# Start order, decay triangle, q scale and sample-state updates moved in a 2-layer hybrid decoder kernel

## The diff under test

- Beginning: SP loads the gate half of unit 0 (8 tiles, 512 KB), x in quarters (two by SP, two by ACT, which also loads the parameters), then the other half, units 1 and 2. ACT casts the first half, makes `xh`, casts the second half and units 1 and 2, takes the squares itself (they were Pool's) around `split_head` of unit 3, and casts unit 4. DVE makes the low part of the first half, all eight `xl`, then the splits of the rest, 1 and 2, and only then the sums in `acc`. PE takes its sums behind unit 1 and not inside unit 0; the factor is spread in unit 2. The first seven steps of the first `gate_up` split the units of `COLD_AHEAD` (0: none). Pool's six DRAM-to-DRAM copies come behind the first factor.
- Mixer: `rqa` is scaled in slot 46 (`dve_q_scale`); the triangle of chunk 1 is made by ACT in slot 27; `dve_U0(1)` moves from slot 33 to 34; `act_s_soft` from 47 to 48.
- Samples' states: `dve_state(0)` runs in slot 70, `pe_outer(1)` and `dve_state(1)` in slot 72; `dve_state(2)` in branch step 2, `dve_state(3)` between the last `mixl` and the first residual. Head 1 uses banks 4 and 5, so it waits for head 0's states. `pe_onorm` moves behind `pe_o_turn` (slot 73), `dve_o_diag` to slot 74 behind `dve_oa`; `pe_o_spread` writes bank 3 and no longer waits for `oal`.

```diff
+        COLD_AHEAD = (4, 5, 0, 6, 0, 7, 8)
 def pe_gate_up  (cold = L == 0 and ph == 0)
-                wait_unit(L, u0 + f)
+                if first and cold:
+                    nc.tensor.wait_ge(first_tail, 1)
+                else:
+                    wait_unit(L, u0 + f)
...
-                if first:
+                if first and cold:
+                    wait_unit(L, u0)
+                elif first:
                     pe_sums(L, n)
...
-                unit(1 + j, (2 + j) % RING, (u0 + 1 + j) % RING, second=j == 0)
+                if cold and j == 1:
+                    pe_sums(L, n)
+                unit(1 + j, (2 + j) % RING, (u0 + 1 + j) % RING, second=j == int(cold))
 def dve_gate_up
+                if first and cold:
+                    dve_factor(L, n)
+                    split_whole(L, RING, 0)
+                    dve_spread(L, n)
 mixer
         def dve_decay_lhs(L, c):
-            if c:
-                VE.wait_ge(a_conv.sem, a_conv.at(L, "stage", LAST_IN_CRAW))
-                VE.wait_ge(g_mix.sem, g_mix.at(L, "conv", LAST_IN_CRAW))
...
+        def act_decay_lhs(L, c):
+            SE.wait_ge(a_conv.sem, a_conv.at(L, "stage", LAST_IN_CRAW))
+            SE.wait_ge(g_mix.sem, g_mix.at(L, "conv", LAST_IN_CRAW))
+            SE.wait_ge(v_conv.sem, v_conv.at(L, "tap3", 4 * LAST_IN_CRAW + 3))
+            SE.wait_ge(v_ba.sem, v_ba.at(L, "g"))
+            for h in range(H):
+                SE.activation(hs(M[c]["B"], h), con[:, K_LE:K_LE + P], ACT.Copy,
+                              scale=g_[:, 4 * c + h:4 * c + h + 1]).then_inc(a_dn.sem, a_dn.mark("tg", c, h))
...
-            VE.wait_ge(g_mix.sem, g_mix.at(L, "q rsqrt"))
-            VE.tensor_scalar(rqa[:, :], rqa[:, :], HEAD_DIM ** -0.5, None, ALU.mult)
+        def dve_q_scale(L):
+            VE.wait_ge(g_mix.sem, g_mix.at(L, "q rsqrt"))
+            VE.tensor_scalar(rqa[:, :], rqa[:, :], HEAD_DIM ** -0.5, None, ALU.mult)
...
-            return ((banks[4], banks[5]), (banks[2], banks[3]))[h % 2]
+            return ((banks[4], banks[5]), (banks[2], banks[3]))[h == 2]
...
-                if m in (0, 2, 4):
-                    dve_state(L, 1 + m // 2)
+                if m == 2:
+                    dve_state(L, 2)
             dve_mix_tail(L, 7)
             split_half(L, U_AD + 3 + AHEAD, 1)
+            dve_state(L, 3)
 scalar
+            act.dma_start(par_all[:, :], params).then_inc(par_in, 16)
+            for n in (1, 3):
+                act.dma_start(x[:, 2 * n * N:2 * (n + 1) * N], xT[:, 2 * n * N:2 * (n + 1) * N]).then_inc(x_in[n], 16)
+            act.wait_ge(first_loaded, 16)
+            nc.scalar.copy(slot(whi, 0, 0, KT), slot(raw, 0, 0, KT)).then_inc(first_head, 1)
...
+            for u in range(1, RING):
+                act.wait_ge(w_loaded[u], 16)
+                nc.scalar.copy(slot(whi, u), slot(raw, u)).then_inc(w_head.sem, 1)
+            for m in range(KT):
+                if m == 2:
+                    split_head(0, RING, 0, 1)
+                if m >= 2:
+                    act.wait_ge(acc_done.sem, m - 1)
+                nc.scalar.activation(tile_of(sq, m % 2), tile_of(x, m), ACT.Square).then_inc(sq_done.sem, 1)
+            split_head(0, RING + 1, 1, 1)
```

More of the change, by code:

```diff
@@ L449, in finish, with unit @@
                 nc.vector.tensor_tensor(hl_tile(f), t, hh_tile(f).bitcast(F32), ALU.subtract).then_inc(h_ready.sem, 1)
-            def unit(f, j, r, first=False):
+            cold = L == 0 and ph == 0
+            def unit(f, j, r, first=False, u=None):
                 e = ph * FT + f
+                if cold and u is not None:
+                    split = lambda: split_whole(L, u, u % RING) if u else None
+                else:
+                    split = lambda: split_whole(L, u0 + f + AHEAD, (r + AHEAD) % RING)
+                if first and cold:
+                    dve_factor(L, n)
+                    split_whole(L, RING, 0)
+                    dve_spread(L, n)
                 nc.vector.wait_ge(gate_ready.sem, gate_ready.at(L, e + 1))
-                split = lambda: split_whole(L, u0 + f + AHEAD, (r + AHEAD) % RING)
-                if first:
+                if first and not cold:
                     split()
@@ L460, in unit @@
                 nc.vector.tensor_tensor(tile_of(gbuf, j), banks[2 * j][:, 0:N], rs[:, :], ALU.mult).then_inc(glu_g.sem, 1)
-                finish(f, j, (lambda: None) if first else split)
-            unit(0, 1, u0 % RING, True)
-            with nc.vector.Fori(0, FT // RING) as i:
+                finish(f, j, split if cold or not first else lambda: None)
+            unit(0, 1, u0 % RING, True, u=COLD_AHEAD[0])
+            for f in range(1, 2 * RING + 1 if cold else 1):
+                unit(f, (f + 1) % RING, (u0 + f) % RING, u=COLD_AHEAD[f])
+            with nc.vector.Fori(2 if cold else 0, FT // RING) as i:
                 for j in range(RING):
@@ L475, in act_gate_up, with unit @@
             u0 = (U_G1, U_G2)[ph]
-            def unit(f, j, r, use):
+            cold = L == 0 and ph == 0
+            def unit(f, j, r, use, u=None):
                 e = ph * FT + f
-                split_head(L, u0 + f + AHEAD, (r + AHEAD) % RING, use)
+                if cold and u is not None:
+                    if u > RING + 1:
+                        split_head(L, u, u % RING, u // RING)
+                else:
+                    split_head(L, u0 + f + AHEAD, (r + AHEAD) % RING, use)
                 nc.scalar.wait_ge(glu_g.sem, glu_g.at(L, e + 1))
@@ L483, in unit @@
                 nc.scalar.copy(hh_tile(f), tile_of(tbuf, j)).then_inc(glu_hh.sem, 1)
-            unit(0, 1, u0 % RING, (u0 + AHEAD) // RING)
-            with nc.scalar.Fori(0, FT // RING) as i:
+            unit(0, 1, u0 % RING, (u0 + AHEAD) // RING, COLD_AHEAD[0])
+            for f in range(1, 2 * RING + 1 if cold else 1):
+                unit(f, (f + 1) % RING, (u0 + f) % RING, 0, COLD_AHEAD[f])
+            with nc.scalar.Fori(2 if cold else 0, FT // RING) as i:
                 for j in range(RING):
@@ L2041, in dve_slot @@
                 dve_q_rope(L, 1)
+                dve_U0(L, 1)
             if s == 38:
@@ L2216, in pe_mix @@
                 pe_branches(L, m, branch)
-                if m == 1:
-                    pe_outer(L, 1 if branch == "a" else 2)
+                if m == 1 and branch == "d":
+                    pe_outer(L, 2)
             for m in range(2, KT):
```

117 lines of the change are left out of this document (65 added, 52 removed).

## What the kernel has to compute

```python
h = x + 0.5 * swiglu_ffn(rms_norm(x, ffn1_norm), w_gate_up, w_down)      # D_FF 2816
u = rms_norm(h, mix_norm)
aq, ak, av, dn_raw, dn_z, dn_b, dn_a, gate_a, gate_d = split_in(u @ w_in)
# A: q, k per-head rms_norm + rope, sliding window 128 with sinks -> @ w_attn_o
# B: conv(4)+silu, l2-normed q, k; gated delta rule, chunked for the prompt:
#    (I + A) sol = rhs, decay = exp(G_i - G_j) for j <= i; per token for the 8 samples:
S = S * exp(g); pred = k^T S; S = S + outer(k, beta * (v - pred)); o = q^T S
# B ends with rms_norm(o) * silu(z) -> @ w_dn_o
h = h + (sigmoid(gate_a) * br_a + sigmoid(gate_d) * br_d) @ w_out
y = h + 0.5 * swiglu_ffn(rms_norm(h, ffn2_norm), ...)
```

## The kernel as it stood

| | |
|---|---|
| runs (3) | 1340.23 us median, 1338.54 to 1347.33 |
| profiled execution | 1340.04 us, of which span 1338.2 us |
| PE busy | 1301.8 us, 97% of the span, 10536 matmuls |
| DVE busy | 920.2 us, 69% |
| ACT busy | 591.7 us, 44% |
| Pool busy | 48.2 us, 4% |
| mean granted TensorE clock | 0.991 |

### One profiled run, no edit

The page is one execution under the profiler, slowest core; times in us unless marked ns, Lnnn a source line. Parts: engine busy times, 40 slices in busy tenths (PEclk is TensorE's granted clock), DMA queues, the critical chain, the costliest instruction groups (busy, mean ns, idle before and its releaser), DMA issues.

```text
span 1338.2 us, 26362 instructions
## 1 busy us (share of the span) xinstructions
PE 1301.8 (97%) x10536; PEld 1276.3 (95%) x10536; DVE 920.2 (69%) x1629; ACT 591.7 (44%) x817; POOL 48.2 (4%) x65
## 2 busy tenths in 40 slices
PE   6999999999999999999999999999999999999999
PEld 5999999989998899999999999998999989999999
DVE  6777656875667977775577775587746678777756
ACT  3544444543345444444444444453414454444444
POOL 4000000101000000000000000001010000000000
PEclk9999999999999999999999999999969999999999
DMA  8555555412333545555555555642213335455554
GB/s 347 177 186 188 189 188 189 158 66 99 103 126 112 203 160 189 185 170 208 190 197 186 188 182 194 218 151 104 90 44 127 120 117 208 163 189 180 171 205 166
DMA packets 33619, 221.86 MB, mean 166 GB/s; under 512 B 4368, under 2 KB 5712, under 8 KB 8048
## 3 DMA queue, kind: packets, MB, share of 16 engines
q1 hardware_dynamic: 29232, 206.92, 43.9%
q10 hardware_dynamic: 4096, 11.72, 2.3%
q0 software_dynamic: 224, 2.28, 0.4%
HBM read 214.69 MB, written 8.49 MB: 167 GB/s over the span
## 4 chain that ended last, share of the span: by engine, by line
PE 83%; DVE 13%; ACT 2%; issue 1%; POOL 0%; DMA 0%; DVEq 0%; ACTq 0%
PE bank L329 25%; PE bank L331 23%; PE bank L330 23%; DVE wlo L310 4%; PE bank L1039 2%; DVE cv L816 1%; PE bank L970 1%; DVE states L1726 1%; PE bank L1058 1%; ACT whi L305 1%; PE bank L1612 1%; POOL rqa L1401 0%; DVE gt L1798 0%; PE bank L1522 0%; DMA raw<-stream 0%
## 5 line engine op out<-in xcount | busy, mean ns | idle before, releaser
L329 PE MATMUL bank<-xh,whi 128*128 128x264 f32 x2032 | 603.5, 297 | 13.4 <-DVE xl L2434 11.4
L330 PE MATMUL bank<-xl,whi 128*128 128x264 f32 x2032 | 579.9, 285 | 0.0
L331 PE MATMUL bank<-xh,wlo 128*128 128x264 f32 x2032 | 579.3, 285 | 0.0
L310 DVE TENSOR_TENSOR wlo<-raw,whi 128x2048 fp32r<-128x2048 f32 (+2 forms) x248 | 439.9, 1778 | 37.7 <-ACT whi L305 31.9
L329 PEld LDWEIGHTS bank<-xh,whi 128*128 128x128 f32 x2032 | 386.8, 190 | 20.0 <-DVE wlo L310 12.9
L330 PEld LDWEIGHTS bank<-xl,whi 128*128 128x128 f32 x2032 | 387.6, 191 | 0.2
L331 PEld LDWEIGHTS bank<-xh,wlo 128*128 128x128 f32 x2032 | 385.2, 190 | 0.0
L305 ACT CAST whi<-raw 128x2048 fp32r<-128x2048 f32 (+2 forms) x192 | 357.0, 1860 | 20.8 <-PE bank L331 11.1
L329 PE MATMUL bank<-hh,whi 128*128 128x264 f32 x704 | 200.3, 285 | 0.0
L331 PE MATMUL bank<-hh,wlo 128*128 128x264 f32 x704 | 199.9, 284 | 0.0
L330 PE MATMUL bank<-hl,whi 128*128 128x264 f32 x704 | 198.7, 282 | 0.0
(11 more groups left out here) (397 smaller groups left out, 1411.5 us busy)
## 6 DMA issues: line engine op xcount, KB each, us to landing
raw<-stream SPq DMA_DIRECT2D x194, 1024.0 KB, 4.8
states<-states ACTq DMA_DIRECT2D x4, 1024.0 KB, 5.1
out_dns<-states ACTq DMA_DIRECT2D x8, 512.0 KB, 2.7
con<-consts SPq DMA_DIRECT2D x1, 1057.0 KB, 10.2
x<-xT SPq DMA_DIRECT2D x2, 528.0 KB, 6.0
kc<-kct ACTq DMA_DIRECT2D x2, 512.0 KB, 7.2
vc<-vct ACTq DMA_DIRECT2D x2, 512.0 KB, 8.0
out_ks<-kcache POOLq DMA_DIRECT2D x2, 508.0 KB, 3.8
```

The lines of the kernel that those rows point to most:

```text
L310: return nc.vector.tensor_tensor(slot(wlo, r, lo, hi), slot(raw, r, lo, hi), slot(whi, r, lo, hi).bitcast(F32), ALU.subtract)
L329: nc.tensor.matmul(out, wh, mh, start=start, stop=False)
L330: nc.tensor.matmul(out, wh, ml, start=False, stop=False)
L331: return nc.tensor.matmul(out, wl, mh, start=False, stop=stop)
```

## Forecast, written ahead of the run

PE was taken as the bound, busy 1301.8 of 1338.2 us, leaving its idle time and low clock to win. Terms 8.7 + 4.4 + 9.3 + 0.3 + 0 + 1.5 + 1.4 = 25.6 off 1340.04 gave 1314.4 us, range 1306 to 1327.

## Timing with the edit

The kernel now needs 1.5% less time.

| | median us | runs |
|---|---|---|
| before | 1342.43 | 1338.54 to 1347.33, 4 runs |
| after | 1321.70 | 1320.40 to 1324.16, 4 runs |

The ratio is 0.9846, 95% interval 0.9807 to 0.9885. The profiled execution of after took 1321.15 us (span 1319.4), that of before 1340.04: 18.9 us between the two. The forecast was 25.6. By the median the change makes the kernel 1.5% faster.

What follows compares the result with a forecast made beforehand.

Steps and rivals of the forecast that it cites:

- beginning, to unit 3: Start of the kernel: unit 3 starts at 29.8 us instead of 38.47, 8.7 us won; bounds 5.5 and 10.3.
- q scaling, waits: Mixer: scaling q five slots later cuts PE's wait for `m0T`, 2.2 us a layer, 4.4 in all; bounds 3.5 and 5.0.
- long fall behind `m0T`: Layer 2, 980.5 to 1001.0 us: the low clock goes with the `m0T` wait, 9.3 us won; bounds 0 and 9.3.
- triangle on ACT: Before chunk 1's decay product: PE's wait shrinks 0.15 us only, 0.3 in all; bounds -1 and +0.6.
- U0 and softmax: Mixer: `dve_U0(1)` only moves its wait, 0 us; softmax behind weight cast and copy of U wins 1.5 for two layers.
- states and end: End of the mixer: waits for `gt` and `mixl` go, a new `xl` wait costs 1.3; net 0.7 a layer, 1.4 us.
- The splits skipped in two of seven steps let DVE catch up: First gate_up: DVE takes 5.1 us a step with a split, PE 5.8, so unit 3 starts at 29.8 us.
- beginning wins half: Rival: sums wait behind ACT's cast of unit 3, or unit 1 lands late; 4.5 instead of 8.7, 1318.6 us; chance 0.12.
- The first half's landing: Start of the kernel: unit 0's first half lands between 3.2 and 5.7 us, taken as 4.8; PE starts at 7.6.
- The first rise of the clock: Start of the kernel: PE dense at once, clock rises 5.9 us later, at 13.5; 2.95 us lost to it.
- one long fall at `m1B`: Rival: the clock falls at the 2 us wait before chunk 1's decay product instead; 1323.7 us; chance 0.17.
- The third rival: Slower: each wait of 2 us or more lets the clock fall some 20 us; 29.9 lost, 1344.3 us; chance 0.03.

Runs made afterwards that it cites:

- 3: The kernel before with the reworked beginning alone; 1347.56 us, ratio 0.9998.
- 1: The changed kernel with Pool's six DRAM-to-DRAM copies issued behind the whole mix of layer 0, not behind its first factor; 1316.37 us, ratio 0.9786.
- 9: The changed kernel with Pool's copies later, triangles in slot 26 and state 3 in the branches, then q scaling put back in slot 41; 1329.70 us.
- 2: The kernel before with the q scaling alone moved from slot 41 to slot 46; 1327.67 us, ratio 0.9870.
- 12: The changed kernel with three edits undone: triangle on DVE, `dve_U0(1)` in slot 33, softmax in slot 47; 1324.16 us, ratio 0.9850.
- 4: The kernel before with the moves of the states and the end of the mixer alone; 1336.51 us, ratio 0.9945.
- experiment 7: The changed kernel with Pool's copies behind the mix of layer 0, and unit 7 split one step earlier in the first gate_up; 1315.10 us, ratio 0.9762.
- experiment 10: The changed kernel with all four quarters of x on SP's queue, ACT's queue having the parameters alone; 1325.69 us, ratio 0.9858.
- 6: The changed kernel with head 3's state update back in the branches (m = 4) instead of behind the last mix tail; 1320.32 us, ratio 0.9796.

## Review

### Why the prediction was right or wrong

The direction and the range (1306 to 1327) held; the likeliest value, 1314.4, was 7.3 us under the median and 6.8 under the profiled execution. By one of its own signs the forecast was wrong: a window at 0.50 of more than 5 us remains, the 6.8 us behind `m1B` in layer 2. The other sign did not come (unit 3 at 30.7, not after 33). That the total came as near as it did is in part luck: the beginning and the other falls gave 9.3 us less than forecast, and the states, U0 and softmax some 2.9 more. The terms:

| term | forecast | measured | by |
|---|---|---|---|
| beginning, to unit 3 | 8.7 | 7.7 (6.9 alone) | timeline; 3 |
| given back by 60 us | 0 | -3.2 of wait, -1.7 of clock | timeline; 1 |
| q scaling, waits | 4.4 | 3.6 to 4.6 | 9, 2; waits |
| long fall behind `m0T` | 9.3 | 9.3 (10.4 on its leg less 1.0 of softmax and U0) | table; 2, 9 |
| triangle on ACT | 0.3 | 0.4 | waits; 12 |
| U0 and softmax | 0 and 1.5 | 2.1 together | 12 |
| states and end | 1.4 | 3.7 | 4 |
| other clock, outside the beginning | 0 | -3.4 | windows |

- **The step that failed is in the beginning**: "The splits skipped in two of seven steps let DVE catch up". It looked at DVE and PE only, and put what is given back behind unit 3 at nothing. The change also issues Pool's six copies behind Pool's first factor, at 25 us instead of 18, and the loads of ACT's queue behind its cast of unit 4, at 23 us instead of 11, so both fall into the stretch in which unit 6 is loaded. Nothing in the sum counted these DMAs, though their new place was written in the change. Unit 6 took 16.1 us, and 4.9 us of the beginning's 7.7 were gone by 60 us. Experiment 1 gives 2.9 of them back. The end of that stretch, unit 7, is late in part by the written order (1.0, experiment 7). The rival "beginning wins half" (4.5) came nearer to the 2.8 that were left, but for other reasons: PE waited 0.3 us for the sums and 0.2 for a low part before unit 3, and no more. ACT's loads alone did no such harm (experiment 1).
- **The first half's landing** was taken as 4.8 and was 5.8. That a half needs less time than a whole was the error: before, the whole unit was there at 5.70. The Trainium skill's rule on queues that share the DMA engines ("DMA: Bandwidth & Descriptors", "Queues, rings and completion order") had led the forecast to about 5.7 for the half, and that time was right, but experiment 10 took the other queue's x away and the half did not come sooner; by that one profile the rule is not what sets it here. The start at 8.67 follows (7.6 forecast): of the 1.1 us, 1.0 is the landing.
- **The first rise of the clock** was forecast at 13.5 us, by the 5.9 us that PE had run without gaps in before. PE's pace doubles at about 13.0, 4.3 us after it became dense, so this part cost some 2.2 us (half of 4.3) and not the 2.95 of the sum. The windows of after, where the clock column says 1.00 in both:

```profile
9.00:13.00 4.00, 4.00 (x20) 4.00 (x20) 3.58 (x7) 2.90 (x6) 0.00 (x0) 1.00 1.02 429
13.00:17.00 4.00, 3.82 (x31) 3.61 (x31) 2.31 (x2) 3.43 (x3) 0.00 (x0) 1.00 1.01 387
```

- **Scale of q and its fall** were right, mechanism and size, and worth more than told: 20 us against the usual executions of before. By their mean clock (0.982 to 0.987) these have about one long fall more than the profiled one, and experiment 4's profile shows a long fall in both layers; but none of those 34 runs is profiled itself, so this is argued and not shown.
- **The other falls** were left in the rivals as one long fall at `m1B`. In the trace it lasted 6.8 us, not 20, and new stretches of 3.4 us came behind the `wlo` and the `xl` wait. The `xl` wait was forecast (1.3; 1.1 came), but not that so short a wait may be followed by a fall. The third rival, falls at many waits, had the mechanism and too high a price: it took some 20 us for each, and they lasted 3.4 to 6.8.
- **States and end**: the waits for `gt` and `mixl` went as forecast and `xl`'s came. That is 2.2 less 1.1, against the forecast's 2.0 less 1.3; `osq`'s and `oal`'s waits of before (1.4 and 1.2 us in two layers) gave way to as much for `dgs`, `odl` and `otok`. The rest of the 1.85 a layer, some 0.7, stands in no wait that the view lists; where it comes from was not tried.
- **Triangle, U0**: the wait changed its engine and not its size; `m0P`'s moved to `m0Y`, as said.
- **Two slips in the sum's bounds**: with the sums 2 us late and the half at 5.7 the beginning wins 8.7 - 2 - 0.9 = 5.8, not 5.5; and the bounds given for the small waits (q 0.6, triangle 0.3, U0 1.3) add up to 2.2, not the 2.7 in the low end. Neither changes whether the range held.

What stays open: why a fall behind the same wait comes in one execution and not in the next (the 2.78 us of experiments 6 and 10), and why it is 3.4 us long or 20. That thin work behind a wait matters is a guess from where the long falls stand; no experiment changed the work and kept the wait. Whether the falls of 3.4 us behind `xl` come from the wait or from the sums that follow it was not separated.

### What to carry to other kernels

When the start of a kernel is put in a new order, list every DMA that each engine's queue issues, with its old and its new time, also those that nobody waits for: they take part of the DMA engines from the loads that PE waits for. A bulk copy that nobody waits for belongs where the weight stream has slack. And before trusting a small gain, look at which waits of some 2 us stand on PE: two lines that took one of them away in each layer were worth 12.6 of the 18.9 us between the profiled executions, and made the time repeatable.

### What had not been expected of the hardware

- One program's executions differ mostly by falls of the clock: 1313.4 us at a mean of 1.000, 1316.4 at 0.997 and 1322.7 at 0.992 in experiment 1; 1338.7 at 0.992 and 1348.4 at 0.985 in before.
- Behind the 2.5 us wait for `m0T` it fell in at least one layer in every profiled execution that has the wait (before, 3, 4 and 9), for 13.7 to 20.5 us; behind waits of 1.0 to 2.8 us for 3.4 to 13.6 us, or not at all.
- The first load of SP's queue was there at nearly the same time with 1 MB as with 512 KB: ACT's cast of it begins at 5.70 us before and at 5.82 after.
- Six copies within DRAM on Pool's queue (2.28 MB) made a 1 MB load on SP's queue take 16.1 us instead of 4.9.
